# A one-layer mixer and MoE kernel: moving attention scores, pooling and value projection in the trunk, and rewriting the stage from the second norm to the first gather

### What does this kernel compute?

```python
h = rmsnorm(x, norm1_g[l])
z = h @ w_cols
y_attn = moba_attention(q, k, v, slopes)
y_rwkv, v_first = rwkv7_time_mix(...)
y_pool = multiscale_pool(z[..., POOL_OFF:POOL_OFF + POOL_WIDTH], pool_w[l], pool_scale[l])
gates = jax.nn.sigmoid(z[..., GATE_OFF:GATE_OFF + GATE_COLS]).reshape(B, S, N_BRANCH, D)
proj = jnp.einsum('bsiw,iwd->bsid', ys, w_branch[l])
merged = jnp.sum(gates * proj, axis=2)
x = x + merged @ w_out[l]
h2 = rmsnorm(x, norm2_g[l])
x = x + hier_moe(h2, router_grp_w[l], router_grp_b[l], router_exp_w[l], router_exp_b[l],
                 exp_w1[l], exp_w3[l], exp_w2[l])
return rmsnorm(x, final_norm_g)

# multiscale_pool, window win of group gi
outs.append((cg - lagged) / jnp.minimum(t1, float(win)) - zf[:, :, gi])

# hier_moe
glog = hf @ rg_w + rg_b
gprob = jax.nn.softmax(glog, axis=-1)
grp = jnp.argmax(glog, axis=-1)
elog = (hf @ re_w + re_b).reshape(T, N_GROUPS, EXPERTS_PER_GROUP)
elog_g = jnp.take_along_axis(elog, grp[:, None, None], axis=1)[:, 0]
top_v, top_i = lax.top_k(elog_g, EXPERT_TOPK)
wts = jax.nn.softmax(top_v, axis=-1) * jnp.take_along_axis(gprob, grp[:, None], axis=1)
...
return (jax.nn.silu(xb @ w1[e]) * (xb @ w3[e])) @ w2[e]
```

### What does the change do?

In the trunk, the attention scores (`at`) move up to the pooling projection, and VectorE handles them ahead of the bonus. The four pooling groups leave the loop over the recurrence's scores (`sc`) and come after the six levels of the triangular solve, and `pw` moves behind `SA0`. The value projection (`av`) is spread between the score pairs, two of its eight products along k after each. At the trunk's end the un-normed sum x2 is transposed as each half of it is there; norm2_g is multiplied into the router's weights, and the row's 1/rms comes in after the router's products. The expert choice is done per token tile with fewer operations, all four identity products that seed the PSUM sums stand between router and `cs`, the first `selp` comes straight from `cand`, and norm2_g is applied to the gathered rows (four ScalarE copies and one VectorE product in place of two copies). The first up group needs only the first half of the gathered rows to start, the first `selT` transpose comes after both up groups, and the last Sqrt table load comes before the last rows are ready. The loads of expert weights are not edited.

```diff
-    plan += [("aq0", 0), ("aq1", 0), ("ak0", 0), ("ak1", 0), ("pool0", 0), ("pool1", 0)]
+    plan += [("aq0", 0), ("aq1", 0), ("ak0", 0), ("ak1", 0), ("pool0", 0)]
+    plan += [(f"at{n}", 0) for n in range(4)] + [("pool1", 0), ("at4", 0), ("at5", 0)]
     plan += [("vn0", 1), ("vn1", 1), ("bn", 1), ("kn", 1), ("bon0", 1), ("bon1", 1)]
-    plan += [(f"sc{n}", 1) for n in range(16)]
-    plan += [(f"at{n}", 0) for n in range(6)]
-    plan += [(f"L{g}", 1) for g in range(4)] + [("av0", 0), ("av1", 0)] + [(f"G1_{g}", 1) for g in range(4)]
+    for t in range(2):
+        plan += [(f"sc{n}", 1) for n in range(8 * t, 8 * t + 8)] + [(f"av{t}", 0)]
+    plan += [(f"L{g}", 1) for g in range(4)] + [(f"G1_{g}", 1) for g in range(4)]
     for b in LEVELS:
         plan += [(f"A{b}_{g}", 1) for g in range(4)]
         plan += [(f"T{b}_{g}", 1) for g in range(4)]
         plan += [(f"G{b}_{g}", 1) for g in range(4)]
     plan += [(f"pt{h}", 0) for h in range(5)] + [("o0", 1)]
     plan += [(f"pt{h}", 0) for h in range(5, 8)] + [("o1", 1)]
-    plan += [("pw", 1), ("pw1", 1)]
-    plan += [("X0", 1), ("gC0a", 0), ("gC0b", 0), ("SA0", 1), ("gC1a", 0), ("gC1b", 0), ("St", 1)]
+    plan += [("X0", 1), ("gC0a", 0), ("gC0b", 0), ("SA0", 1), ("pw", 1), ("pw1", 1), ("gC1a", 0), ("gC1b", 0), ("St", 1)]
     plan += [(f"pC{n}", 0) for n in range(4)]
     plan += [("X1e", 1), ("X1o", 1), ("gA0a", 0), ("gA0b", 0), ("SA1", 1), ("gA1a", 0), ("gA1b", 0)]
     plan += [("Y0", 1), ("Y1e", 1), ("Y1o", 1)]
@@ -81,8 +82,8 @@
     plan += [("mu0", 1), ("mu1", 1), ("gB0a", 0), ("gB0b", 0), ("va0", 1), ("va1", 1)]
     plan += [("gg0", 1), ("gg1", 1), ("gB1a", 0), ("gB1b", 0)]
     plan += [(f"pB{n}", 0) for n in range(4)]
-    plan += [("wo0", 0), ("wo1", 0), ("wo2", 0), ("h2T0", 1), ("h2T1", 1), ("wo3", 0)]
-    plan += [("rt0", 1), ("h2T2", 1), ("h2T3", 1), ("rt1", 1), ("cs", 1)]
+    plan += [("wo0", 0), ("wo1", 0), ("wo2", 0), ("x2T0", 1), ("x2T1", 1), ("rt0", 1), ("x2T2", 1), ("wo3", 0)]
+    plan += [("x2T3", 1), ("rt1", 1), ("cs", 1)]
...
-            for i in range(2):
-                project(f"pool{i}", w, 2, 2 * i, hT, KD)
+            project("pool0", w, 2, 0, hT, KD)
+            wait_drained(pe, "aq0", "aq1", "ak0", "ak1")
+            attention_scores(0)
+            attention_scores(2)
+            project("pool1", w, 2, 2, hT, KD)
+            attention_scores(4)
...
+                t, first = n // 8, n % 8
+                w = need_piece("av")
+                b = open_fill(f"av{t}") if first == 0 else bank(f"av{t}")
+                for k in (first, first + 1):
+                    mm = pe.matmul(b, hT[:, k, t * P:(t + 1) * P], w[:, k, :], start=(k == 0), stop=(k == KD - 1))
+                if first == 6:
+                    close_fill(f"av{t}", mm)
...
-            def output(t, half):
+            def output(t, half, first=0, last=KD):
                 name = f"wo{2 * t + half}"
-                b = open_fill(name)
+                b = open_fill(name) if first == 0 else bank(name)
                 w = need_piece(f"wo{half}")
-                for k in range(KD):
+                for k in range(first, last):
                     if t == half == 0:
                         need("merged_ok", 4 + k // 2 + 1)
                     mm = pe.matmul(b, merged[:, k, t * P:(t + 1) * P], w[:, k, :], start=(k == 0), stop=(k == KD - 1))
+                if last == KD:
+                    close_fill(name, mm)
+
+            def x2_transposes(t, half):
+                name = f"x2T{2 * t + half}"
+                b = open_fill(name)
+                wait_drained(pe, f"wo{2 * t + half}")
+                for i in range(4):
+                    k = 4 * half + i
+                    mm = pe.transpose(b[:, i * P:(i + 1) * P], x2[:, t, k * P:(k + 1) * P], ident[:])
                 close_fill(name, mm)
 
-            def h2_transposes(t):
-                for half in range(2):
-                    name = f"h2T{2 * t + half}"
-                    b = open_fill(name)
-                    for i in range(4):
-                        need("h2_ok", t + 1)
-                        k = 4 * half + i
-                        mm = pe.transpose(b[:, i * P:(i + 1) * P], h2[:, t, k * P:(k + 1) * P], ident[:])
-                    close_fill(name, mm)
-
-            def router(t):
-                b = open_fill(f"rt{t}")
-                for k in range(KD):
-                    if k % 4 == 0:
-                        wait_drained(pe, f"h2T{2 * t + k // 4}")
-                    mm = pe.matmul(b[:, 0:NG + NE], hT[:, k, t * P:(t + 1) * P], router_w[:, k, :],
+            def router(t, half):
+                b = open_fill(f"rt{t}") if half == 0 else bank(f"rt{t}")
+                wait_drained(pe, f"x2T{2 * t + half}")
+                for k in range(4 * half, 4 * half + 4):
+                    mm = pe.matmul(b[:, 0:NG + NE], x2T[:, k, t * P:(t + 1) * P], router_w[:, k, :],
                                    start=(k == 0), stop=(k == KD - 1))
-                close_fill(f"rt{t}", mm)
+                if half == 1:
+                    close_fill(f"rt{t}", mm)
 
             def start_sum(t, half):
                 pe.matmul(ps[:, 2 * t + half, :], ident[:], x2[:, t, half * 512:(half + 1) * 512],
@@ -825,30 +833,34 @@
             output(0, 0)
             output(0, 1)
             output(1, 0)
-            h2_transposes(0)
-            output(1, 1)
-            need("rw_in", 32)
-            router(0)
-            wait_drained(pe, "wo0", "wo1", "wo2", "wo3")
-            h2_transposes(1)
-            router(1)
-
-            start_sum(0, 0)
-            start_sum(0, 1)
-            need("eexp_in", 1)
-            start_sum(1, 0)
+            x2_transposes(0, 0)
+            x2_transposes(0, 1)
+            output(1, 1, 0, 4)
+            need("rwg_ok", 1)
+            router(0, 0)
+            router(0, 1)
+            x2_transposes(1, 0)
+            output(1, 1, 4, 6)
+            router(1, 0)
+            output(1, 1, 6, KD)
+            x2_transposes(1, 1)
+            router(1, 1)
+
+            for t in range(TT):
+                start_sum(t, 0)
+                start_sum(t, 1)
 
             need("tri_ones_ok", 2)
             need("cs_in", 1)
             b = open_fill("cs")
...
             def first_up_group():
                 for q in range(4):
                     pe.wait_ge(chunk_in[q], 64)
+                    if q == 2:
+                        pe.wait_ge(s["xgb_ok"], 1)
...
-                pe.wait_ge(s["xg_ok"], i * 2 + 2)
+                pe.wait_ge(s["xga_ok"], i + 1)
                 if d == 0:
                     first_up_group()
                 else:
+                    pe.wait_ge(s["xgb_ok"], i + 1)
                     up_group(j, d, 0, b)
                 up_group(j, d, 1, b)
+                if d == 0:
+                    pe.wait_ge(s["selw_ok"], 1)
+                    transpose_sel(7)
+                    pe.wait_ge(s["selT_ok"], 1)
...
+                    wait_drained(a, f"wo{2 * t + half}")
+                    a.activation(xhat[:, t, 0:4, :].rearrange("p k c -> p (k c)"), x2[:, t, half * 512:(half + 1) * 512], ACT.Square,
+                                 accum_out=half_sq[:, t, half:half + 1]).then_inc(s["x2ssq"], 1)
+                    need("x2ssq", 3 * t + half + 1)
+                    if half == 0:
+                        a.activation(small[:, 12 + t:13 + t], half_sq[:, t, 0:1], ACT.Identity, scale=1.0 / D,
+                                     bias=small[:, 4:5]).then_inc(s["x2bias"], 1)
+                        need("x2bias", t + 1)
+                a.activation(small[:, 14 + t:15 + t], half_sq[:, t, 1:2], ACT.Sqrt, scale=1.0 / D,
+                             bias=small[:, 12 + t:13 + t]).then_inc(s["x2ssq"], 1)
+                need("rstd2_ok", t + 1)
+                a.activation(xhat[:, t, :, :], x2[:, t, :].rearrange("p (c k) -> p k c", k=KD), ACT.Copy,
+                             scale=rstd2[:, t:t + 1]).then_inc(s["xhat_ok"], 1)
 
...
             def gathered_copy(b, count, source):
                 a.wait_ge(s["gathered"], count)
-                a.activation(xg[b][:, 0:4, :].rearrange("p k c -> p (k c)"), ps[:, source, :], ACT.Copy).then_inc(s["xg_ok"], 1)
+                for k in range(4):
+                    ins = a.activation(xg[b][:, k, :], ps[:, source, k * P:(k + 1) * P], ACT.Copy, scale=g2_rows[:, k:k + 1])
+                ins.then_inc(s["xga_ok"], 1)
...
                 else:
+                    a.wait_ge(s["hid_ok"], i + 1)
+                    a.activation(small[:, 58:59], small[:, 4:5], ACT.Sqrt)
                     a.wait_ge(s["last_half"], 2)
...
+            need("rw_in", 32)
+            v.tensor_tensor(router_w[:], router_w[:], par[:, pc["norm2_g"]:pc["norm2_g"] + KD].unsqueeze(2).to_broadcast(
+                [P, KD, NG + NE]), ALU.mult).then_inc(s["rwg_ok"], 1)
+            for gi in range(CT):
+                pool_group(gi)
...
+            def row_scale(t):
```

(215 more changed lines are left out.)

105 lines of the change are left out of this document (24 added, 81 removed).

### What does the profiler show before the change?

The page is one execution under the profiler, slowest core; times in us unless marked ns, Lnnn a source line. Parts: engine busy times, 40 slices in busy tenths (PEclk is TensorE's granted clock), DMA queues, the critical chain, the costliest instruction groups (busy, mean ns, idle before and its releaser), DMA issues.

```text
span 871.5 us, 9355 instructions
## 1 busy us (share of the span) xinstructions
PE 693.2 (80%) x4006; PEld 458.8 (53%) x4006; DVE 170.1 (20%) x340; ACT 121.1 (14%) x238; POOL 23.2 (3%) x69
## 2 busy tenths in 40 slices
PE   5999968999999999998995764955846748659545
PEld 4888845998888878845551321511513315215111
DVE  1248187231010032423310010100100101001002
ACT  2223114545100102012100000000000000000003
POOL 5300000000000000000000000000000000000000
PEclk9999988999998999997998797887987978869878
DMA  8925320300222415954399999999999999999994
GB/s 273 350 97 183 108 97 1 144 2 2 97 97 96 152 71 205 418 229 182 130 431 424 430 428 426 429 427 426 432 426 429 429 426 431 426 429 430 426 418 172
DMA packets 36524, 244.70 MB, mean 281 GB/s; under 512 B 2535, under 2 KB 3629, under 8 KB 24717
## 3 DMA queue, kind: packets, MB, share of 16 engines
q1 hardware_dynamic: 36028, 243.31, 68.4%
q0 software_dynamic: 464, 0.94, 0.4%
HBM read 243.19 MB, written 1.05 MB: 280 GB/s over the span
## 4 chain that ended last, share of the span: by engine, by line
PE 57%; DMA 34%; SPq 3%; DVE 3%; issue 2%; ACT 1%; ACTq 0%; POOL 0%; DVEq 0%; POOLq 0%
DMA ring<-in_exp_w_dram 34%; PE ps L491 25%; PE ps L880 8%; PE ps L799 3%; PE ps L902 3%; PE ps L638 2%; PE ps L649 2%; PE ps L614 2%; SPq L312 2%; SPq L307 1%; PE ps L621 1%; DVE arena L1329 1%; PE ps L861 1%; PE ps L890 1%; PE ps L822 1%
## 5 line engine op out<-in xcount | busy, mean ns | idle before, releaser
L880 PE MATMUL ps<-ring,xg 128*32 128x512 f32 x384 | 136.1, 724 | 63.5 <-DMA late_scan<-in_exp_w_dram 63.5
L491 PE MATMUL ps<-hT,ring 128*128 128x256 f32 x800 | 176.7, 383 | 0.0
L880 PE MATMUL ps<-arena,xg 128*32 128x512 f32 x336 | 129.1, 740 | 59.6 <-DMA ring<-in_exp_w_dram 59.6
L491 PEld LDWEIGHTS ps<-hT,ring 128*128 128x128 f32 x800 | 153.1, 192 | 22.3 <-issue 1.3
L880 PEld LDWEIGHTS ps<-ring,xg 128*32 128x32 f32 x384 | 31.4, 130 | 114.5 <-issue 114.5
L880 PEld LDWEIGHTS ps<-arena,xg 128*32 128x32 f32 x336 | 28.8, 132 | 106.7 <-issue 106.7
L880 PE MATMUL ps<-late_mixer,xg 128*32 128x512 f32 x128 | 72.2, 728 | 0.0
L880 PE MATMUL ps<-late_scan,xg 128*32 128x512 f32 x112 | 63.9, 735 | 0.0
L861 PE MATMUL ps<-selp,gm 128*128 128x128 f32 x256 | 62.4, 404 | 1.2 <-DVE selp L1501 1.2
L861 PEld LDWEIGHTS ps<-selp,gm 128*128 128x128 f32 x256 | 61.6, 335 | 2.1 <-DVE selp L1501 2.1
L1553 DVE TENSOR_TENSOR arena<-arena,ps 128x512 f32<-128x512 f32 x8 | 5.5, 688 | 286.3 <-PE ps L880 286.3
(11 more groups left out here) (325 smaller groups left out, 772.5 us busy)
## 6 DMA issues: line engine op xcount, KB each, us to landing
ring<-in_exp_w_dram SPq DMA_DIRECT2D x34, 2048.0 KB, 19.0
arena<-in_exp_w_dram SPq DMA_DIRECT2D x32, 2048.0 KB, 19.5
ring<-in_w_in_dram SPq DMA_DIRECT2D x13, 2048.0 KB, 8.7
late_mixer<-in_exp_w_dram SPq DMA_DIRECT2D x11, 2048.0 KB, 23.7
late_scan<-in_exp_w_dram SPq DMA_DIRECT2D x11, 2048.0 KB, 28.5
ring<-in_w_branch_dram SPq DMA_DIRECT2D x3, 2048.0 KB, 7.8
arena<-in_exp_w_dram SPq DMA_DIRECT2D x12, 512.0 KB, 10.8
ring<-in_w_out_dram SPq DMA_DIRECT2D x2, 2048.0 KB, 7.8
```

Source lines behind the costliest of these rows:

```text
L491: mm = pe.matmul(b[:, i * T:(i + 1) * T], w[:, k, (c0 + i) * P:(c0 + i + 1) * P], rhs[:, k, :], start=(k == 0), stop=(k == nk - 1))
L880: mm = pe.matmul(ps[strip(e), 4 + g, :], xg[b][:, k, strip(e)], w[:, k, :], start=(k == 0), stop=(k == KD - 1))
```

### What were the times without the change?

| | before |
|---|---|
| median of 3 runs | 873.85 us |
| profiled execution | 873.23 us |
| its span | 871.5 us |
| TensorE busy | 693.2 us (80%) |
| VectorE busy | 170.1 us (20%) |
| ScalarE busy | 121.1 us (14%) |
| mean granted TensorE clock | 0.903 |
| DMA, 36524 packets | 244.70 MB |
| chain that ended last | PE 57%, DMA 34%, SPq 3%, DVE 3% |

### Did it help?

The edit saved 2.2% of the run time.

The changed kernel took 854.65 us (median of 4 runs, 854.35 to 855.18) against 873.65 us: 19.0 us less, a ratio of 0.9781 (95% interval 0.9764 to 0.9798). The profiled execution took 854.48 us, its span 852.7 us, mean granted clock 0.9.

A forecast was written before the change was run, and what follows sets the result against it. Two stages carry it: VectorE's masks with the value projection, and last output add to gather; then DMA is 0.98 busy. 13 + 9 + 1 + 1.3 = 24.3 us gives 849.5; weighing the gather's clock, 848.5 us, range 843.5 to 853.5.

The forecast's parts named there:

- score pairs with value projection: Trunk: pairs fill gaps of the projection; some 19 us for both together, within the stretch from 111.9 to 151.3.
- the router's products: Before the gather: router pieces delay the last output product about 1.6 us; after it the router takes 0.5 us.
- its reason for the slow gather: First gather: its 7.93 us were put down to half clock, as a rate of 0.25 us a product suggests.
- Trunk, 13 us forecast: Score masks and value projection: pooling moved to VectorE's slack and score pairs filling projection gaps take 13 us off.
- last masks and block fills: Trunk: 4 us for these, part of what replaces the 39 us from 111.9 to 151.3.
- Gather 9 us sooner beyond the trunk: Last output add to gather: 18 us in series become 7.3 us, so the gather starts about 9 us sooner.
- up to 4 more if TensorE stays high: First gather, 7.93 us at supposed half clock: a high TensorE clock saves up to 4 us more.
- First up group without the VectorE copies: Start of the expert stage: the first up group no longer waits for two VectorE copies, saving 1 us.
- The expert stage would only slide: From 440 us on: DMA 0.98 busy with unchanged loads; the whole stage only slides, so trunk gains reach the end.
- The table load, 1.3 us off the end: Kernel's end: the late table load of 1.28 us goes off the end.
- the way to the other side: Trunk: clock at 1.2 GHz for some 30 us and a stalled solve, ending near 876 us; slower by over 0.2%: 0.02.

### Why the direction was right and the size too large

The kernel got 19.0 us faster (873.65 to 854.65 us) for two causes that add up, each shown by a run. With the trunk's old order alone put back it took 863.49 us (8.8 us more), so the order is worth 8.8 us; with the new order alone in the kernel before it took 865.58 us, 8.8 us less than its 874.39. The rest, about 10 us, is the stage from the output products to the first up group. The forecast was 848.5 us (843.5 to 853.5), with terms of 13, 9, 1 and 1.3 us and up to 4 more for the clock. Two of its terms were mis-sized, score pairs with value projection and the router's products, and its reason for the slow gather was wrong. The terms came out so:

- **Trunk, 13 us forecast, 7.9 measured** (the triangular solve's first block products moved from 153.09 to 145.21). The mechanism held: VectorE, busy 23.35 of 25.5 us with masks and pooling, had kept TensorE waiting. The step that failed is "some 19 us" for the recurrence's score pairs and the value projection together. They took 24.1 us (116.46 to 140.54), as TensorE then is the bound: a pair takes 1.06 to 1.13 us and its share of the projection 1.91 us, eight times 2.98 us. The trace of the kernel before already gave more than 19: eight pairs of 1.11 us and the projection's 13.73 are 22.6 us; the forecast treated the pairs as filling gaps, and the projection's products leave none. Against that, last masks and block fills took 2.2 us where 4 were put, and the solve's first transposes 2.47 where they had taken 1.75. Also, the profiled run was 1.2 us late before this stretch (68.13 against 66.97 us at the same products), the six other changed kernels 0.2 to 0.7. Counted from those products the new order gained 9.0 us, and 9.1 us when it was put alone into the kernel before.
- **Gather 9 us sooner beyond the trunk, 6.2 measured** (416.49 to 402.38 is 14.1, less 7.9). The router's pieces were put too small. Those ahead of the last output product, with their transposes, took 3.0 us (the first eight products along k alone 1.71), so that product ended 3.1 us later within the stage in place of 1.6. From the last add to the gather were 8.7 us in place of 7.3: the router's last four products took 1.09 us and not 0.5, the choice 3.7 and not 3.2, the rest are short waits. The order held: before, that stretch was 18.0 us, with the seed products in it. But not all of the gain is order: before, 10.6 of the 18.0 us went by at a granted clock of 0.52, the router's eight products taking 3.53 us against 1.71 and eight transposes 1.90 us against 0.87 for the same instructions at full clock. The new stage ran at 1.00, with the old trunk too, and the old stage at 0.71 with the new trunk, so the clock came with the stage and not with the trunk.
- **The gather, "up to 4 more if TensorE stays high": 4.1 us came, for another cause.** The step that blamed the clock for 7.93 us was wrong (0.25 us is the rate of an instruction, and each product here shows as two). Before, its weight loads read every eighth fp32 element and took 335 ns each, at granted clocks of 0.80 and of 1.00 alike; the change has ScalarE write the rows in the order in which they are read, and a load takes 192 ns. With only the plain layout put back the gather took 7.90 us again and the kernel 857.23 us. A high clock alone would have given some 0.2 us: a later gather of the kernel before ran at full clock and still took 7.7 us. The layout pays only where the clock is high, though, as it was here: the router's loads, which have no step, took 333 ns where the clock was 0.50.
- **First up group without the VectorE copies, 1 us forecast, 1.1 measured.** It started at the gather's end, not 1.10 us behind it.
- **The expert stage would only slide: right.** From the first up group's end to the last load's landing were 418.42 us before and 418.44 after, at 426 GB/s. The down groups slowed in between (710 to 734 ns an instruction against 623 to 633) and nothing came of it.
- **The table load, 1.3 us off the end: given back.** It is off the chain, but the last down products took 3.49 us at a granted clock of 0.55 where they had taken 1.97 at 1.00, so the end from the last landing is 14.13 us and was 13.57.

So 7.9 + 6.2 + 4.1 + 1.1 - 0.6 = 18.7 us, against a difference of 18.8 us between the two spans. The terms that the forecast summed to 24.3 us came to 14.6. That the total still came within 6.2 us of the forecast was luck: the gather's 4.1 us, of which the forecast booked 1 us, came from a layout change that it had not counted.

What was forecast as the way to the other side, a trunk at half clock for some 30 us, did not come: the solve's stretch from 145 to 201 us ran at 1.00.

In the trunk, neither move is all of it. With pooling back between the masks the kernel took 858.33 us, with the value projection back in one block 856.08 us, with both back 859.07 us, the solve's products starting 3.3, 1.4 and 7.4 us later. Bringing the attention scores ahead gave only 0.6 us at that point.

### What carries over to other kernels?

When a side engine stalls TensorE, sum TensorE's own work of that stretch before booking the gain: work moved into the gaps fills them, and the stretch cannot get shorter than that sum (here 24.1 us, not 19). When a product is slow, look at the duration of its weight loads beside the clock: a load that is slow at full clock points to the layout, while at half clock it tells nothing. Here a layout that cost ScalarE 1.0 us more a token tile, off the chain, saved 4.1 us of a 7.93 us gather. A gain ahead of a full DMA stream arrives whole if it moves what starts the stream: from the first up groups' end to the last landing were 418.42 us before and 418.44 after.

### What did the runs show of the hardware?

A 128 x 128 fp32 weight load took 335 ns with a step of 32 bytes between elements and 192 ns without, at a granted clock of 1.00 both times, and with the step 312 to 338 ns over all 256 loads of a run whatever the clock. Loads without a step do depend on the clock: the router's 16 in the kernel before, at 0.50, had a median of 333 ns, so that at half clock the two layouts look alike, and only a load at full clock tells them apart:

```profile
L817 PEld LDWEIGHTS ps<-router_w,hT x16: 288/333/338, 404.3 to 407.5; 128*128 128x128 f32 x16
```

ScalarE's scaled copy of 128x1024 fp32 took 2.16 us reading with the 32-byte step and 1.15 us reading in order.

The last down products had two durations in eight kernels: 3.28 to 3.56 us (the kernel after, and those with trunk, pooling or projection put back) and 1.92 to 1.97 us (the kernel before, the one with the trunk's new order alone, and those with the plain layout and with pooling and projection both back). The granted clock of the stretch, after and with the plain layout:

```profile
838.60:842.20 3.60, 3.59 (x17) 0.76 (x18) 0.69 (x1) 0.02 (x1) 0.00 (x0) 0.55 0.00 0
```

```profile
842.30:845.00 2.70, 2.70 (x18) 0.90 (x19) 0.69 (x1) 0.60 (x1) 0.00 (x0) 1.00 0.00 0
```

Both follow a stretch of some 30 us at 0.82 and 0.83 with TensorE busy about half of it. What decides which level the last products meet stays open: three of the four at full clock have the long gather, the fourth has the short one. The Trainium skill, "TensorE: Matmul & The Clock Gate", section "HAM oscillation — how this bites in real kernels", says that waits for loads between bursts of products let the clock fall. The 0.81 of the expert stage agrees; which burst meets which level is worth 1.6 us here, more than the table load that the change took off the end.
